# Attention probabilities leave PSUM in one copy, their split moves to SBUF, and each re-read head gets a place of its own

## The chip, the cores and the metric

The kernel runs on one core of one Trainium2 chip. The metric is the device time of one execution in microseconds (us). A core has TensorE (PE in the profile: matmuls and transposes, results go to PSUM), VectorE (DVE), ScalarE (ACT), GpSimd (POOL, which works from SBUF) and SyncE (SP, which here only starts transfers). Each engine has an instruction queue of its own and works through it in order; semaphores tie the queues together.

## The reference

One layer of a decoder trunk in float32, for 1024 tokens of width 1024. The part that matters here is the mixer: sixteen heads of 64 columns, eight with dilated sliding windows and eight with a forget gate, all of them causal.

```python
h = rmsnorm(x, g_mix)
z = h @ w_in                                    # q, k, v of 16 heads, and a gate
s = einsum('bqhd,bkhd->bhqk', q, k) * scale + bias   # bias: ALiBi and dilation, or c[t] - c[s]
p = softmax(s)                                  # causal
y = einsum('bhqk,bkhd->bqhd', p, v)
x = x + concat(y of all heads) @ w_out
...
x = x + cross_attention(rmsnorm(x, g_xattn), rmsnorm(mem, g_mem))
x = x + relu(rmsnorm(x, g_mlp) @ w_up)**2 @ w_down
y = rmsnorm(x, g_final)
```

## The kernel before

Every float32 product is made of three products in the format fp32r: both operands are split into a rounded part (hi) and a rest (lo), and hi x hi, hi x lo and lo x hi are added up in PSUM. Usually ACT makes the rounded part by a copy and DVE the rest by a subtraction (`lo_part`, L1228, one line for all rests).

The heads are worked off in eight pairs (`pair_pe`, `pair_act`, `pair_dve`, `pair_pool`, p = 0 to 7). A pair has 16 steps; step u has one head and one block of 128 queries, with n = KEY_BLOCKS[u] blocks of 128 keys: 1, 2, 1, 2, 7, 8, 3, 4, 7, 8, 3, 4, 5, 6, 5, 6. One list of events, `pair_steps`, is written out by hand and gives the order for all the engines; each engine does its part of every event. For a step u the list has:

- QK: PE's scores for step u+1 into psS[(u+1) % 2] (`scores`, L642 and L643); DVE adds the mask, writes S and its row maximum (L1351).
- T: PE transposes S of step u, exponentiated by then, back into psS[u % 2] (L714). ACT copies it, rounded, to pT_hi (L1058), then does exp of step u+1 (L1027). DVE subtracts pT_hi from PSUM into pT_lo (L1400, booked at L1228). Only then may PE write the next scores into this psS buffer: QK of u+2 waits for pT_lo (L718).
- VT, in steps 6 and 10: transposes of the next pair's V, split by ACT (L1032) and DVE. Scores(8) and scores(12) wait for these.
- PV, in even steps from 2 on for the query tile that ended two steps before, and for the last tile at the end of step 15: products of pT_hi and pT_lo with V (L759). ACT copies one half of the result (o_low, L1072), DVE adds the other (y_out, L1378), POOL stores it in y_rows in HBM (L585) and waits for it to land.
- tile: a tile of the next pair's projections is evacuated, for Q and K by four copies on ACT (L1004) and two instructions on DVE (L1277, L1280). "last" is the sixth such tile, in step 0 of the next pair.
- G: some of the 144 projection products of the next pair (L631), with which PE fills its time. `gaps()` estimates the room of each step and spreads them by it.
- RT, in step 15: the row sums are transposed and inverted, and POOL stores them in inv_rows.

Pair 7 has no next pair, so no G. In its steps 2 to 8 (Y_STEPS) the finished heads of pairs 0 to 6 are read back (`y_load`, L515): SP loads y_raw and its reciprocals y_inv into one of two buffers, POOL multiplies (L599), ACT rounds into act_hi (L1050), DVE writes the rest into act_lo. In the steps after that, 42 products of the output projection (P, L694) are made for two token tiles. After pair 7, 84 more of them are made for four tiles while the last head is read back.

In pairs 1, 3 and 5 the mask is reloaded before the next pair's first step; SP starts it behind a weight load (L489 to L491), and DVE waits for it before QK of step 15.

Of the kernel before, what the change touches and what calls it, by code (L numbers as in the profile page):

```python
# [32 lines left out]
P = 128  # L33
T = 1024
# [7 lines left out]
PAIRS = 8  # L42
STEPS = 16
# [35 lines left out]
def gaps():  # L79


    room = []
    for u in range(STEPS):
        n, n1 = KEY_BLOCKS[u], KEY_BLOCKS[(u + 1) % STEPS]
        scores = 0.24 * (1 + (n1 > 4)) + 0.11 * n1
        outputs = 0.12 * 2 * PT_SIZE[u // 2 - 1] / 2 if u % 2 == 0 and u else 0.0
        room.append(max(0.3, 1.1 + 0.3 * n - outputs) + max(0.0, 0.3 + 0.11 * n1 - scores))
    return room


def pair_steps(has_next):
# [11 lines left out]
    done = early = 0  # L103
    complete = None
    for u in range(STEPS):
# [9 lines left out]
        if u and u % 2 == 0:  # L115
            order.append(("PV", u // 2 - 1))
# [13 lines left out]
        if not has_next:  # L130
            if u in Y_STEPS:
                order.append(("Y", Y_STEPS.index(u)))
            if u > Y_STEPS[-1]:
                upto = round(EARLY_PRODUCTS * (u - Y_STEPS[-1]) / (STEPS - 1 - Y_STEPS[-1]))
                while early < upto:
                    t, r0 = divmod(early, Y_PRODUCTS)
                    r1 = min(Y_PRODUCTS, r0 + upto - early)
                    order.append(("P", t, r0, r1))
                    early += r1 - r0
# [20 lines left out]
Y_STEPS = (2, 3, 4, 5, 6, 7, 8)  # L160
Y_PRODUCTS = 3 * (PAIRS - 1)
EARLY_PRODUCTS = 2 * Y_PRODUCTS
# [4 lines left out]
def hybrid_layer(nc, x, mem, g_mix, w_in, b_forget, w_out, g_xattn, g_mem, w_xq, w_xk, w_xv, w_xo,  # L167
# [55 lines left out]
    pT_lo = at("pT_lo", [P, PT_BLOCKS, P], f32r, 75)  # L223
    S = at("S", [P, S_BLOCKS * P], f32, 86)
# [4 lines left out]
    y_raw = [at(f"y_raw{i}", [P, T], f32, 98 + 8 * i) for i in range(2)]  # L229
    y_inv = [at(f"y_inv{i}", [P, T], f32, 102 + 8 * i) for i in range(2)]  # L230
# [39 lines left out]
    with ExitStack() as ctx:  # L270
# [42 lines left out]
        tr_done = sem("tr_done")  # L313
        pT_hi_done = sem("pT_hi_done")
# [5 lines left out]
        inv_done = sem("inv_done")  # L320
        inv_free = sem("inv_free")
        inv_stored = sem("inv_stored")
        y_free = sem("y_free")
        y_stored = sem("y_stored")
        y_loaded = [sem(f"y_loaded{i}") for i in range(2)]
# [103 lines left out]
        def _(sp):  # L429
# [85 lines left out]
            def y_load(k):  # L515

                i = k % 2
# [4 lines left out]
                if k >= 2:  # L522
                    sp.wait_ge(y_lo, k - 1)
                sp.dma_start(y_raw[i][:], y_rows[k]).then_inc(y_loaded[i], 16)
# [49 lines left out]
        def _(pool):  # L574
            pool.sem_inc(y_free, 2)
            pool.sem_inc(inv_free, 1)

            def pair_pool(p, par, has_next):
                for ev in pair_steps(has_next):
                    kind, u = ev[0], ev[1]  # L580
                    if kind == "PV":
                        h, i = Q_TILES[u]
                        rows = y_rows[bass.ds(p, 1), h * HEAD:(h + 1) * HEAD, i * 2 * P:(i + 1) * 2 * P]
                        pool.wait_ge(o_out, p * N_Q_TILES + (u + 1))
                        pool.dma_start(rows.rearrange("o d n -> (o d) n"), y_out[u % 2][:]).then_inc(y_stored, 16)  # L585
                        pool.wait_ge(y_stored, p * (16 * N_Q_TILES) + 16 * (u + 1))
                        pool.sem_inc(y_free, 1)
                    elif kind == "RT":
# [20 lines left out]
        def _(pe):  # L609
# [97 lines left out]
            def pair_pe(p, par, has_next):  # L707
                for ev in pair_steps(has_next):
# [7 lines left out]
                    elif kind == "QK":  # L716
                        if u >= 2:
                            pe.wait_ge(pT_lo_done, p * 16 + (u - 1))  # L718
# [12 lines left out]
                    elif kind == "RT":  # L731
                        pe.wait_ge(pT_lo_done, p * 16 + 15)
# [222 lines left out]
        def _(act):  # L955
# [92 lines left out]
            def y_hi_out(k):  # L1048
                act.wait_ge(y_scaled, k + 1)
                nc.scalar.activation(act_hi[:, k, :], y_raw[k % 2][:], ACT.Copy).then_inc(y_hi, 1)  # L1050

            def pair_act(p, par, has_next, splits):
                for ev in pair_steps(has_next):
                    kind, u = ev[0], ev[1]
                    if kind == "T":
                        n = KEY_BLOCKS[u]
                        act.wait_ge(tr_done, p * 16 + (u + 1))
                        nc.scalar.activation(pt_places(pT_hi, u), psS[u % 2][:, 0:n * P].rearrange("p (b n) -> p b n", n=P),  # L1058
                                             ACT.Copy).then_inc(pT_hi_done, 1)
# [166 lines left out]
        def _(dve):  # L1226
# [410 lines left out]
```

## Time and profile before

| | |
|---|---|
| median of 3 runs | 1778.73 us (1778.67 to 1785.14) |
| profiled execution, its own time | 1784.1 us |
| its span | 1782.4 us |
| PE matmuls busy | 1639.2 us, 92% |
| DVE busy | 814.7 us, 46% |
| ACT busy | 618.7 us, 35% |
| POOL busy | 56.8 us, 3% |
| mean granted clock of TensorE | 0.972 |

The span runs from the first to the last instruction of the profiled execution; the rows of the trace belong to this execution and not to the median. The granted clock is a share of full speed (1 is 2.4 GHz, 0.5 is 1.2 GHz). The attention stage lies between about 78 and 684 us. Matmuls are pipelined, so their durations overlap; the distance from one start to the next tells what one costs.

### The profile page before, as it was taken

What the parts mean: (1) busy time and instruction counts of PE and PEld (TensorE: products, weight loads), DVE (VectorE), ACT (ScalarE), POOL (GpSimd) and SP (SyncE); (2) the same over time, 40 slices, a digit from 0 to 9 for tenths busy, and PEclk for the clock granted to TensorE, in tenths of its full rate; (3) what the DMA queues carried; (4) which work ended last, traced back from release to release, by engine and by line L of the source; (5) the groups of instructions that cost most, each with busy time, mean ns of one, the idle gap of its engine ahead of it and who ended that gap; (6) DMA issues with size and microseconds to landing.
All of it is one profiled execution on the core that took longest, in us unless ns stands there. A gap on an engine that the chain in (4) does not pass through costs nothing.

```text
span 1782.4 us, 21618 instructions
## 1 busy us (share of the span) xinstructions
PE 1639.2 (92%) x8024; PEld 1370.6 (77%) x8024; DVE 814.7 (46%) x1371; ACT 618.7 (35%) x1084; POOL 56.8 (3%) x84
## 2 busy tenths in 40 slices
PE   5998888979889459999999999999999999999997
PEld 4777777767777348798888788888888888888886
DVE  6455555555555443564245155342434242424235
ACT  5455545546455432442135034130303030303032
POOL 0000000000000221000000000000000000000000
PEclk9999999999999669999999999999999999999999
DMA  5011111011110435233110111120202020203012
GB/s 181 17 32 34 45 31 33 19 44 31 31 45 20 124 99 188 65 94 107 47 48 24 48 48 47 49 71 24 72 22 82 12 82 12 82 12 92 2 35 95
DMA packets 103538, 100.07 MB, mean 56 GB/s; under 512 B 5392, under 2 KB 87568, under 8 KB 103472
## 3 DMA queue, kind: packets, MB, share of 16 engines
q1 hardware_dynamic: 101184, 95.14, 17.4%
q0 software_dynamic: 2304, 4.26, 1.0%
q8 instruction: 31, 0.51, 0.1%
q14 instruction: 19, 0.16, 0.0%
HBM read 90.80 MB, written 9.11 MB: 56 GB/s over the span
## 4 chain that ended last, share of the span: by engine, by line
PE 73%; DVE 9%; ACT 8%; issue 5%; DMA 4%; POOL 1%; SPq 0%; DVEq 0%; ACTq 0%; POOLq 0%
PE psG L614 17%; PE psG L616 17%; PE psG L615 17%; PE psG L631 9%; DVE S L1351 2%; PE psS L714 2%; PE psS L642 2%; PE psO L759 2%; ACT khh L1004 2%; PE psS L643 2%; PE psS L885 1%; PE psS L694 1%; DVE w_lo L1228 1%; DVE pT_lo L1228 1%; ACT w_hi L959 1%
## 5 line engine op out<-in xcount | busy, mean ns | idle before, releaser
L614 PE MATMUL psG<-act_hi,w_hi 128*128 128x512 f32 x640 | 249.5, 390 | 0.0
L616 PE MATMUL psG<-act_hi,w_lo 128*128 128x512 f32 x640 | 249.0, 389 | 0.0
L615 PE MATMUL psG<-act_lo,w_hi 128*128 128x512 f32 x640 | 249.0, 389 | 0.0
L614 PE MATMUL psG<-w_hi,a_hi 128*128 128x512 f32 x512 | 200.1, 391 | 0.7
L615 PE MATMUL psG<-w_lo,a_hi 128*128 128x512 f32 x512 | 199.2, 389 | 0.0
L616 PE MATMUL psG<-w_hi,a_lo 128*128 128x512 f32 x512 | 199.2, 389 | 0.0
L1197 ACT ACTIVATE r_ff<-psG 128x512 f32<-128x512 f32 x64 | 38.3, 598 | 446.4 <-PE psG L616 446.4
L1228 DVE TENSOR_TENSOR w_lo<-raw,w_hi 128x1024 fp32r<-128x1024 f32 x126 | 154.1, 1225 | 68.7 <-ACT w_hi L1046 44.9
L1571 DVE TENSOR_TENSOR X<-X,psG 128x512 f32<-128x512 f32 x128 | 87.9, 687 | 212.8 <-PE psG L616 212.8
L1046 ACT ACTIVATE w_hi<-raw 128x1024 fp32r<-128x1024 f32 x104 | 108.8, 1049 | 146.0 <-PE psG L616 82.1
L631 PE MATMUL psG<-act_hi,w_hi 128*128 128x512 f32 x368 | 153.3, 417 | 5.4 <-DVE act_lo L1228 3.5
L631 PE MATMUL psG<-act_lo,w_hi 128*128 128x512 f32 x368 | 150.5, 409 | 0.0
L631 PE MATMUL psG<-act_hi,w_lo 128*128 128x512 f32 x368 | 149.9, 407 | 0.0
L642 PE MATMUL psS<-khh,qhl 128*128 128x512 f32 (+2 forms) x192 | 74.0, 386 | 81.9 <-DVE pT_lo L1228 64.6
L1351 DVE CUSTOM_DVE_ANT_0 S<-psS,mask 128x128 f32<-128x128 f32 (+7 forms) x128 | 96.8, 756 | 102.8 <-PE psS L643 87.3
L1058 ACT ACTIVATE pT_hi<-psS 128x128 fp32r<-128x128 f32 (+7 forms) x128 | 83.3, 651 | 163.2 <-PE psS L714 160.7
L616 PEld LDWEIGHTS psG<-act_hi,w_lo 128*128 128x128 f32 x640 | 120.1, 188 | 25.1
L615 PEld LDWEIGHTS psG<-act_lo,w_hi 128*128 128x128 f32 x640 | 120.2, 188 | 24.8
L614 PEld LDWEIGHTS psG<-act_hi,w_hi 128*128 128x128 f32 x640 | 120.1, 188 | 24.8
L1027 ACT ACTIVATE S<-S,row_max 128x128 f32<-128x128 f32 (+7 forms) x128 | 99.1, 774 | 77.0 <-DVE row_max L1351 76.4
L642 PEld LDWEIGHTS psS<-khh,qhl 128*128 128x128 f32 x192 | 38.5, 201 | 106.5 <-DVE pT_lo L1228 72.0
L614 PEld LDWEIGHTS psG<-w_hi,a_hi 128*128 128x128 f32 x512 | 96.1, 188 | 23.8 <-DVE a_lo L1228 4.1
(162 smaller groups left out, 2761.4 us busy)
## 6 DMA issues: line engine op xcount, KB each, us to landing
raw<-in_w_up_dram SPq DMA_DIRECT2D x32, 512.0 KB, 4.2
raw<-in_w_down_dram SPq DMA_DIRECT2D x32, 512.0 KB, 3.2
raw<-in_w_in_dram SPq DMA_DIRECT2D x22, 512.0 KB, 4.0
X<-in_x_dram SPq DMA_DIRECT2D x16, 512.0 KB, 8.2
y_rows<-y_out POOLq DMA_DIRECT2D x64, 64.0 KB, 1.9
raw<-in_w_out_dram SPq DMA_DIRECT2D x8, 512.0 KB, 3.8
y_raw<-y_rows SPq DMA_DIRECT2D x8, 512.0 KB, 3.5
y_inv<-inv_rows SPq DMA_DIRECT2D x16, 256.0 KB, 5.0
```

Source lines behind the costliest of these rows:

```text
L614: nc.tensor.matmul(dst, sh, mh, start=(k == 0), stop=False)
L615: nc.tensor.matmul(dst, sh, ml, start=False, stop=False)
L616: mm = nc.tensor.matmul(dst, sl, mh, start=False, stop=(k == n - 1))
L631: mm = nc.tensor.matmul(psG[j % 2][:], a, b, start=(r == 0), stop=(r == 23))
L642: nc.tensor.matmul(dst, qhl[par][h][:, rows_q], khh[par][h][:, keys], start=True, stop=False)
L1027: nc.scalar.activation(S_of(u), S_of(u), ACT.Exp, bias=row_max[:, u % 2:u % 2 + 1], scale=-1.0, accum_out=row_sum[par][:, at_:at_ + 1]).th ...
L1046: nc.scalar.activation(w_hi[slot][:], raw[i][:], ACT.Copy).then_inc(hi_done, 1)
L1058: nc.scalar.activation(pt_places(pT_hi, u), psS[u % 2][:, 0:n * P].rearrange("p (b n) -> p b n", n=P), ACT.Copy).then_inc(pT_hi_done, 1)
L1197: nc.scalar.activation(r_ff[:, j % 2, :], psG[j % 2][:], ACT.Relu).then_inc(relu_out, 1)
L1228: nc.vector.tensor_tensor(dst, src, hi.bitcast(f32), ALU.subtract).then_inc(sem_, 1)
L1351: nc.vector.tensor_tensor_reduce(out=S_of(u), in0=psS[u % 2][:, 0:n], in1=mask[:, T - n:T], scale=-1.0, scalar=3.0e38, op0=ALU.add, op1=AL ...
L1571: nc.vector.tensor_tensor(X[:, t, cs], X[:, t, cs], psG[half][:], ALU.add).then_inc(tile_out, 1)
```

## The change

- T: ACT copies the transposed probabilities whole, in float32, to pT_all. Scores of step u+2 wait for this copy alone. DVE then rounds pT_all to pT_hi, from SBUF, and POOL subtracts pT_hi from pT_all in place (pT_lo has the same address).
- PV comes a step later, in odd steps from 3 on; the seventh query tile's thus in step 15, ahead of the eighth's.
- `gaps()` follows that, and the last step is given 2.0 more of room. The products of steps 0 to 15 go from 6, 8, 5, 8, 12, 16, 2, 10, 10, 16, 1, 11, 7, 13, 6, 13 to 6, 7, 7, 5, 14, 13, 9, 2, 13, 12, 8, 2, 11, 9, 11, 15.
- POOL no longer waits for a y_out store right behind it: the buffer is freed in a later step (`y_freed`), for the last two tiles at the end of the pair. ACT's o_low waits for the y_out before it.
- Pair 7: Y_STEPS becomes 4, 6, 8, 9, 11, 13, 14. Each head has its own y_raw in the place of act_lo's rows for it, so the rest is written in place; y_inv has four buffers. The 42 early products come six at a time, in the step after each Y.

```diff
-        outputs = 0.12 * 2 * PT_SIZE[u // 2 - 1] / 2 if u % 2 == 0 and u else 0.0
+        outputs = 0.12 * 2 * PT_SIZE[u // 2 - 1] / 2 if u % 2 and u > 2 else 0.0
         room.append(max(0.3, 1.1 + 0.3 * n - outputs) + max(0.0, 0.3 + 0.11 * n1 - scores))
+    room[-1] += 2.0
...
-        if u and u % 2 == 0:
+        if u > 2 and u % 2:
             order.append(("PV", u // 2 - 1))
...
-            if u > Y_STEPS[-1]:
-                upto = round(EARLY_PRODUCTS * (u - Y_STEPS[-1]) / (STEPS - 1 - Y_STEPS[-1]))
-                while early < upto:
-                    t, r0 = divmod(early, Y_PRODUCTS)
-                    r1 = min(Y_PRODUCTS, r0 + upto - early)
-                    order.append(("P", t, r0, r1))
-                    early += r1 - r0
+            if u - 1 in Y_STEPS:
+                k = Y_STEPS.index(u - 1)
+                for t in range(2):
+                    order.append(("P", t, 3 * k, 3 * k + 3))
...
-Y_STEPS = (2, 3, 4, 5, 6, 7, 8)
+Y_STEPS = (4, 6, 8, 9, 11, 13, 14)
...
+    pT_all = at("pT_all", [P, PT_BLOCKS, P], f32, 75)
...
-    y_raw = [at(f"y_raw{i}", [P, T], f32, 98 + 8 * i) for i in range(2)]
-    y_inv = [at(f"y_inv{i}", [P, T], f32, 102 + 8 * i) for i in range(2)]
+    y_raw = [at(f"y_raw{k}", [P, T], f32, 32 + 4 * k) for k in range(PAIRS)]
+    y_inv = [at(f"y_inv{i}", [P, T], f32, 98 + 4 * i) for i in range(4)]
...
+            def y_freed(p, u):
+                pool.wait_ge(y_stored, p * (16 * N_Q_TILES) + 16 * (u + 1))
+                pool.sem_inc(y_free, 1)
...
+                        if u == N_Q_TILES - 1:
+                            y_freed(p, u - 1)
                         pool.wait_ge(o_out, p * N_Q_TILES + (u + 1))
                         pool.dma_start(rows.rearrange("o d n -> (o d) n"), y_out[u % 2][:]).then_inc(y_stored, 16)
-                        pool.wait_ge(y_stored, p * (16 * N_Q_TILES) + 16 * (u + 1))
-                        pool.sem_inc(y_free, 1)
+                        if u == N_Q_TILES - 1:
+                            y_freed(p, u)
+                    elif kind == "T":
+                        pool.wait_ge(pT_hi_done, p * 16 + (u + 1))
+                        nc.gpsimd.tensor_tensor(pt_places(pT_lo, u), pt_places(pT_all, u), pt_places(pT_hi, u).bitcast(f32),
+                                                ALU.subtract).then_inc(pT_lo_done, 1)
+                        if u >= 4 and u % 2 == 0:
+                            y_freed(p, u // 2 - 2)
...
                         if u >= 2:
-                            pe.wait_ge(pT_lo_done, p * 16 + (u - 1))
+                            pe.wait_ge(pT_all_done, p * 16 + (u - 1))
...
-                        nc.scalar.activation(pt_places(pT_hi, u), psS[u % 2][:, 0:n * P].rearrange("p (b n) -> p b n", n=P),
-                                             ACT.Copy).then_inc(pT_hi_done, 1)
+                        nc.scalar.activation(pt_places(pT_all, u), psS[u % 2][:, 0:n * P].rearrange("p (b n) -> p b n", n=P),
+                                             ACT.Copy).then_inc(pT_all_done, 1)
...
                         act.wait_ge(pv_done, p * N_Q_TILES + (u + 1))
+                        if u:
+                            act.wait_ge(o_out, p * N_Q_TILES + u)
...
-                        dve.wait_ge(pT_hi_done, p * 16 + (u + 1))
-                        lo_part(pt_places(pT_lo, u), psS[u % 2][:, 0:n * P].rearrange("p (b n) -> p b n", n=P),
-                                pt_places(pT_hi, u), pT_lo_done)
+                        dve.wait_ge(pT_all_done, p * 16 + (u + 1))
+                        nc.vector.tensor_copy(pt_places(pT_hi, u), pt_places(pT_all, u)).then_inc(pT_hi_done, 1)
```

## Rows read from the trace of the kernel before

**Rows 1.** All waits: who waited for whom, us in total, times, longest.
```profile
PE psS L642 <- DVE pT_lo L1228: 64.6, 30, 11.3
...
PE psO L759 <- DVE pT_lo L1228: 19.2, 8, 5.4
```

**Rows 2.** PE's waits from 227 to 300 us (pair 2).
```profile
PE psS L642 <- DVE V L1228: 2.4, 2, 1.5
PE psS L642 <- DVE pT_lo L1228: 2.4, 2, 2.1
PE psO L759 <- DVE pT_lo L1228: 1.2, 1, 1.2
```

**Rows 3.** PE's waits from 602 to 686 us (pair 7).
```profile
PE psS L642 <- DVE pT_lo L1228: 39.7, 7, 11.3
```

**Rows 4.** PE's timeline: start, us, line, out<-in, shape, count, idle before and releaser.
```profile
97.07 0.39 PE L631 MATMUL psG<-act_hi,w_lo 128*128 128x512 f32 x1
...
99.12 0.39 PE L631 MATMUL psG<-act_hi,w_lo 128*128 128x512 f32 x1
...
270.07 0.36 PE L759 MATMUL psO<-pT_hi,V 128*128 128x256 f32 x1
...
271.99 0.44 PE L631 MATMUL psG<-act_hi,w_hi 128*128 128x512 f32 x1
273.38 0.50 PE L642 MATMUL psS<-khh,qhl 128*128 128x512 f32 x1 [0.95 <-DVE V L1228]
```

**Rows 5.** PE's timeline, scores(3) of pair 2 and of pair 3.
```profile
233.78 0.39 PE L642 MATMUL psS<-khh,qhl 128*128 128x256 f32 x1 [2.10 <-DVE pT_lo L1228]
...
303.75 0.39 PE L642 MATMUL psS<-khh,qhl 128*128 128x256 f32 x1 [2.10 <-DVE pT_lo L1228]
```

**Rows 6.** Groups by line: count | busy us, mean ns of one | idle before.
```profile
L1027 ACT ACTIVATE S<-S,row_max 128x128 f32<-128x128 f32 (+7 forms) x128 | 99.1, 774 | 77.0 <-DVE row_max L1351 76.4
L1351 DVE CUSTOM_DVE_ANT_0 S<-psS,mask 128x128 f32<-128x128 f32 (+7 forms) x128 | 96.8, 756 | 102.8 <-PE psS L643 87.3 <-DMA mask<-const_masks_dram 11.2 <-DMA bias_rows<-gate_e 2.8
L1228 DVE TENSOR_TENSOR pT_lo<-psS,pT_hi 128x128 fp32r<-128x128 f32 (+7 forms) x128 | 96.6, 755 | 28.1 <-ACT pT_hi L1058 27.2
...
L1058 ACT ACTIVATE pT_hi<-psS 128x128 fp32r<-128x128 f32 (+7 forms) x128 | 83.3, 651 | 163.2 <-PE psS L714 160.7 <-DMA bias_rows<-gate_e 1.8
...
L1004 ACT ACTIVATE khh<-psG 64x512 fp32r<-64x512 f32 x64 | 37.8, 591 | 3.1 <-PE psG L631 2.4
...
L1072 ACT ACTIVATE o_low<-psO 64x256 f32<-64x256 f32 x64 | 24.4, 382 | 25.0 <-PE psO L759 23.6
...
L599 POOL TENSOR_TENSOR y_raw<-y_raw,y_inv 128x1024 f32<-128x1024 f32 x8 | 18.6, 2339 | 16.0 <-DMA y_rows<-y_out 8.5 <-DMA y_inv<-inv_rows 7.5
...
L1339 DVE CAST cum_hi<-cum 8x1024 fp32r<-8x1024 f32 x1 | 0.7, 682 | 0.0
```

**Rows 7.** DVE's timeline in pair 2, step 0: the last tile's rest.
```profile
231.67 1.39 DVE L1280 TENSOR_TENSOR klb<-psG,khh 64x512 fp32r<-64x512 f32 x2 [2.76 <-ACT khh L1004]
```

**Rows 8.** DVE's timeline at the end of pair 1.
```profile
223.04 0.29 DVE L1351 CUSTOM_DVE_ANT_0 S<-psS,mask 128x128 f32<-128x128 f32 x1 [3.59 <-DMA mask<-const_masks_dram]
```

**Rows 9.** PE's timeline, the last V products of pairs 6 and 7.
```profile
585.26 0.39 PE L759 MATMUL psO<-pT_hi,V 128*128 128x256 f32 x1 [0.27 <-DVE pT_lo L1228]
...
682.21 0.39 PE L759 MATMUL psO<-pT_hi,V 128*128 128x256 f32 x1 [0.41 <-DVE pT_lo L1228]
```

**Rows 10.** POOL's and DVE's timelines; y_raw's instructions with min/median/max ns.
```profile
600.14 4.64 POOL L599 TENSOR_TENSOR y_raw<-y_raw,y_inv 128x1024 f32<-128x1024 f32 x2 [1.79 <-DMA y_rows<-y_out]
...
603.59 2.28 DVE L1228 TENSOR_TENSOR act_lo<-y_raw,act_hi 128x1024 fp32r<-128x1024 f32 x1 [6.06 <-ACT act_hi L1050]
...
L1228 DVE TENSOR_TENSOR act_lo<-y_raw,act_hi x8: 1218/1226/2279, 603.6 to 697.6; 128x1024 fp32r<-128x1024 f32 x8
```

**Rows 11.** PE in stretches of 10 us: us, busy (instructions), granted clock, DMA.
```profile
230.00:240.00 10.00, 7.90 (x33) 0.83 0.22 59
...
300.00:310.00 10.00, 7.16 (x35) 1.00 0.26 66
```

More of the change, by code:

```diff
@@ L102, in pair_steps @@
     order = []
-    done = early = 0
+    done = 0
     complete = None
@@ L156 @@
 Q_LAST = ((0, 0), (1, 0), (0, 1), (1, 1))
-Y_STEPS = (2, 3, 4, 5, 6, 7, 8)
+Y_STEPS = (4, 6, 8, 9, 11, 13, 14)
 Y_PRODUCTS = 3 * (PAIRS - 1)
-EARLY_PRODUCTS = 2 * Y_PRODUCTS
 VT_STEPS = (6, 10)
@@ L313, in hybrid_layer @@
         tr_done = sem("tr_done")
+        pT_all_done = sem("pT_all_done")
         pT_hi_done = sem("pT_hi_done")
@@ L320, in hybrid_layer @@
         inv_done = sem("inv_done")
+        inv_stored = sem("inv_stored")
+        y_stored = sem("y_stored")
+        y_free = sem("y_free")
         inv_free = sem("inv_free")
[L322 to L325, printed above, removed]
+        y_loaded = [sem(f"y_loaded{i}") for i in range(4)]
         y_scaled = sem("y_scaled")
@@ L515, in y_load @@
             def y_load(k):
-                i = k % 2
+                i = k % 4
                 sp.wait_ge(y_stored, 16 * N_Q_TILES * (k + 1))
@@ L521, in y_load @@
                     sp.wait_ge(tile_done, body_tile(PAIRS - 1, -1))
-                if k >= 2:
-                    sp.wait_ge(y_lo, k - 1)
-                sp.dma_start(y_raw[i][:], y_rows[k]).then_inc(y_loaded[i], 16)
+                if k >= 4:
+                    sp.wait_ge(y_scaled, k - 3)
+                sp.dma_start(y_raw[k][:], y_rows[k]).then_inc(y_loaded[i], 16)
                 for h in range(2):
@@ L597, in y_scale @@
             def y_scale(k):
-                pool.wait_ge(y_loaded[k % 2], 48 * (k // 2 + 1))
-                nc.gpsimd.tensor_tensor(y_raw[k % 2][:], y_raw[k % 2][:], y_inv[k % 2][:], ALU.mult).then_inc(y_scaled, 1)
+                pool.wait_ge(y_loaded[k % 4], 48 * (k // 4 + 1))
+                nc.gpsimd.tensor_tensor(y_raw[k][:], y_raw[k][:], y_inv[k % 4][:], ALU.mult).then_inc(y_scaled, 1)
             with pool.Fori(0, 3) as it:
@@ L731, in pair_pe @@
                     elif kind == "RT":
-                        pe.wait_ge(pT_lo_done, p * 16 + 15)
+                        pe.wait_ge(pT_all_done, p * 16 + 15)
                         nc.tensor.transpose(psS[0][:, HALF:HALF + P], row_sum[par][:], ident[:]).then_inc(sums_turned, 1)
@@ L1049, in y_hi_out @@
                 act.wait_ge(y_scaled, k + 1)
-                nc.scalar.activation(act_hi[:, k, :], y_raw[k % 2][:], ACT.Copy).then_inc(y_hi, 1)
+                nc.scalar.activation(act_hi[:, k, :], y_raw[k][:], ACT.Copy).then_inc(y_hi, 1)
             def pair_act(p, par, has_next, splits):
@@ L1362, in y_split @@
                 dve.wait_ge(y_hi, k + 1)
-                lo_part(act_lo[:, k, :], y_raw[k % 2][:], act_hi[:, k, :], y_lo)
+                lo_part(act_lo[:, k, :], y_raw[k][:], act_hi[:, k, :], y_lo)
             def pair_dve(it, p, par, has_next, splits):
```

## The prediction

> **What bounds the kernel now.** I read the list of waits first. PE's matmuls set the end, and in the attention stage, where the change lies, PE stands mostly for two things that DVE's pT_lo releases: the scores matmul that wants its psS buffer back, and the V products [rows 1]. The obvious reading is that some 84 us are to be had, since the change takes DVE out of both paths. So I looked where they lie. In pair 2, one of the seven pairs that have projection products, PE waits 6 us: 2.4 for pT_lo at scores, 2.4 for V, which the change leaves alone, and 1.2 at the last V products [rows 2]. Pair 7, with no projection products, holds 39.7 of the 64.6 us [rows 3]. Two stages, then, and two sums. PE's timeline shows what lies between the waits: a projection product starts every 0.228 us (97.07 to 99.12, nine intervals) and the sixteen V products of a large tile, 270.07 to 271.99, take 0.12 us each [rows 4]. From one scores(3) to the next, pair 2 lasts 69.97 us [rows 5].
>
> **What each part costs.** In a step u with n key blocks the chain is transposes T(u), ACT's copy, DVE's subtraction, scores(u+2). The subtraction (0.755 us in the mean, n = 4.5) leaves it; ACT's copy stays, only its target is new (0.651) [rows 6]. DVE's copy from SBUF is not in the trace at this shape. Below it is bounded by the CAST, 0.68 us for 1024 columns, above by a subtraction, 1.2; I take the CAST, the same kind of operation: 0.4 us at n = 4.5. POOL's subtraction is bounded below by DVE's 0.755, above by POOL's multiplication of two SBUF operands, 2.34 us for 1024 columns; I take POOL's rate, 0.285 us a block, 1.3 us at n = 4.5 [rows 6]. That makes 20.5 us a pair (72 blocks), beside nine stores, in some 70 us: POOL is no bound. PV a step later covers its latency in steps 3 to 15, as a whole step of 3 to 5 us lies between. The new wait of ACT's o_low on the earlier y_out has a step of room, so nothing; if not, the pT copies behind it would be late. POOL's queue holds a y_out store behind each subtraction, but two buffers and a store freed a step later leave room.
>
> What is late next decides. *Steps 1 and 2.* Scores(3) stood 2.1 us for pT_lo(1), as DVE first did klb (231.67, 1.39 us) behind four copies of the last tile on ACT [rows 5, 7]. Now it goes 1.7 us earlier, but T(2) right behind it needs exp(2), which needs the max that follows the same klb. Gain 0.1.
>
> *Scores(8)*, the first V wait, 1.5 us. Its release comes from the V copies after exp(7) and isn't touched. What covers it is: PV(2), 1.92 us, leaves step 6, and by the new gaps() seven more products (2 to 9), 1.6 us, come in. The wait grows by 0.3.
>
> *Scores(12)*, the second, 0.95 us [rows 4]. From T(9) on, PV(4) (1.92) leaves, PV(3) (eight products, 0.96) enters, and products go from 17 to 20 (0.69): cover less by 0.27. And o_low of PV(3), 0.38 us [rows 6], now lies on ACT ahead of the Q tile's four copies, which DVE's tile rest, max(11), exp(11) and the V copies follow in a row. The wait grows by 0.7.
>
> *T(13)*, a new wait. The K tile is now evacuated in step 11, behind PV(4). From the end of PV(4): o_low 0.4, four copies 2.4, klb 1.4, max 1.0, exp 1.0, hops 0.5, together 6.7. PE has in that time two products, scores(13), T(12), eleven products and scores(14): 5.2. So 1.5.
>
> *PV(7)*, 1.2 us now. PV(6) (1.44 us) and two more products come ahead of it, and the tile's copies no longer stand before pT(15): the wait goes, with the 0.3 left at other scores.
>
> An even pair (0, 2, 4, 6) therefore changes by -1.2 - 0.3 - 0.1 + 0.3 + 0.7 + 1.5 = +0.9 us. In pairs 1, 3 and 5 the mask's reload holds DVE before max(16) (223.04) [rows 8], and PV(7) waits up to 5.4 us behind it [rows 1]. There the last term is another: after the mask come a copy of 0.5 and POOL's 1.75 us for six blocks, 0.15 of hops, against one subtraction of 0.95: +1.45. The Q tile's rest now also comes after the mask, and holds the next pair's first product by 0.4. The steps before bring +2.1 by the terms above, less PV(6) and one product (1.7), which now lie under the mask wait. Sum +2.3. The seven pairs: 4 x 0.9 + 3 x 2.3 = +10.5 us.
>
> *Pair 7*, from PV(7) of pair 6 (585.26) to its own (682.21), takes 97.0 us [rows 9]. Today the y blocks stall it: two buffers, so each load waits for an earlier block. With a place for each head the loads leave the chain. But POOL does the multiplication behind its subtraction, ACT's pT and DVE's max stand behind the block's copy and split, and all are in order. One y step then costs: copy 0.4, subtraction 1.3, multiplication 2.34, ACT's copy 1.05 (estimate, pT's rate at 1024 columns), split 1.23 [rows 10], max 0.76, exp 0.77, T 0.7 (estimate: 4.5 transposes at the lower clock, as PE is mostly idle there), pT 0.65: 9.2 us, with hops less overlap 9.3. Seven make 65. The nine other steps cost exp 0.77, T 0.7, pT 0.65 and 0.5 of hops and accumulator reads, 2.6 each: 23.4. Then three store issues ahead of a multiplication, 3, the w_out splits, 3, and the last copy and subtraction, 2.3: 96.7. I take 96: -1 us. Behind it, PV(7)'s store comes later by some 3 us, since POOL has the reciprocals' store and PV(6)'s first; the 84 products that follow (19 us) cover that, and it costs up to 3 if they don't.
>
> Sum: +10.5 - 1 = +9.5 us on the profiled execution's 1784.1 (span 1782.4) gives 1793.6; that execution lies 5.4 above the median of the runs shown, so I forecast 1788.
>
> Of a DVE operation beside POOL the trace shows this: DVE's y split, two SBUF operands, takes 1.23 us in the median and 2.28 at most; the first one started at 603.59, during POOL's second multiplication (the pair ran from 600.14 to 604.78), and ended 1.1 us after it [rows 10]. So one stands while the other runs. The Trainium skill (SBUF — State Buffer, Who interferes with whom) has this as an exclusive lock, which a copy in a two-port mode takes too; the trace agrees for the subtraction, and no run here shows the copy. By that rule the sum stays, as in pairs 0 to 6 the next copy or weight split comes after POOL has ended; without it, too.
>
> **The rivals.**
> *Pair 7 opens up* (faster). What speaks for it: today's stalls reach 11.3 us [rows 3], and my 9.3 takes every hop in order, with slow transposes. If POOL's subtraction is ready before the y block is wanted, a y step falls to 2.34 + 1.05 + 1.23 + 0.76 + 0.77 + 0.7 + 0.65 = 7.5; seven make 52.5, and with 26 of the 31.7 for the rest it is 78.5 in place of 97, -18.5. It decides from a y step below some 8 us on. With pairs at +5 to +10.5 the time is 1765 to 1771, with pairs at 0 1760; middle 1766. Against it: ACT and DVE stand for the block in any case.
> *The waits cancel* (no change): cover and chain come out even, pairs within 0.5 us: 1779.
> *The clock* (slower still). After the 2.1 us wait at 233.78 the granted clock over 230 to 240 is 0.83, that is 3.4 us at the lower level (1.2 GHz), 1.7 lost; after the same wait at 303.75 it stays at 1.00 (2.4 GHz) [rows 5, 11]. After 0.95 and 1.5 us pair 2 shows none. My two V waits become 1.8 and 1.65. If each draws such a stretch, 14 x 1.7 = 24 us less its part in the sum: 1803 to 1812.
> *POOL holds DVE further*: if also DVE's operations with one PSUM operand stand while POOL subtracts, y_out, the vT copy and the tile rests slip, some 1 us a pair on the path: 1795.
>
> **Chances.** Forecast 0.45 (own range 1781 to 1797: the pairs +3 to +18, pair 7 from -6 to +5); pair 7 opens up 0.22; cancel 0.15; clock 0.13; POOL holds DVE 0.05. A measurement of this kernel tells about 0.5%, 8.9 us, from no change. Faster: 0.22. Same: cancel, and 0.20 of the forecast's own, 0.35. Slower: 0.25 of the forecast, clock and hold, 0.43. The range 1766 to 1803 cuts half of the first rival and most of the clock's upper end.
>
> **What would show it.** Scores(u+2) released by ACT; PE's pT_lo waits gone in pairs 0 to 6; V waits near 1.8 and 1.65; T(2) and T(13) waiting for exp, some 1.6 and 1.5; after each mask PV(7) waiting for POOL; a pair of even number at 70.9. In pair 7 y splits 9 us apart or more, with ACT and DVE waiting for POOL. Wrong if T(13) and the V waits stay short, if the copy takes far from 0.4, or if pair 7 falls under 88 us.

## The result, and the profile after

The changed kernel takes 1795.97 us (median of 6 runs, 1791.90 to 1800.00), the kernel before, timed beside it, 1781.62 us (6 runs, 1778.67 to 1785.14): ratio 1.0077 [1.0061, 1.0093], slower by 11 to 17 us. The forecast was 1788.0, from the three runs then shown (median 1778.73). The profiled execution took 1794.41 us (span 1792.7), 10.3 us more than that of before; 9.5 were forecast. Between the medians the change costs 14.35 us, where the forecast's 1788 meant 9.3. The profiled execution of before lies 2.5 us above its median and that of after 1.6 below, so the profile's closer agreement is in part luck. By the landmarks of both timelines that difference divides so:

| stretch | forecast | profiled |
|---|---|---|
| to PV(7) of pair 6 (585.26 before, 592.27 after) | +10.5 | +7.0 |
| from there to PV(7) of pair 7 (96.95 before, 98.36 after) | -1 | +1.4 |
| behind it, to the end of the span | 0 | +1.9 |

All waits of the kernel after: who waited for whom, us in total, times, longest.

```profile
PE psS L726 <- ACT S L1039: 30.4, 27, 2.1
PE psG L706 <- DVE act_lo L1242: 29.0, 7, 7.1
PE psS L654 <- DVE V L1242: 25.0, 14, 1.9
PE psO L771 <- POOL pT_lo L595: 15.7, 4, 4.8
...
PE psS L654 <- ACT pT_all L1070: 8.5, 10, 2.3
```

The 64.6 us in which scores waited for pT_lo [rows 1] are gone, as the edit means. Three other waits have come: transposes for exp (30.4, was 2.1), early products for act_lo (29.0), and more for V (25.0, was 17.3 by the list of before). The groups by line show what the new operations cost (count, busy us, mean ns, then idle time before them).

```profile
L595 POOL TENSOR_TENSOR pT_lo<-pT_all,pT_hi 128x128 fp32r<-128x128 f32 (+7 forms) x128 | 181.4, 1419 | 378.1 <-DVE pT_hi L1414 365.9 <-DMA y_rows<-y_out 12.2
...
L1070 ACT ACTIVATE pT_all<-psS 128x128 f32<-128x128 f32 (+7 forms) x128 | 83.1, 649 | 156.8 <-PE psS L726 154.6 <-DMA bias_rows<-gate_e 1.6
...
L1414 DVE CAST pT_hi<-pT_all 128x128 fp32r<-128x128 f32 (+7 forms) x128 | 61.7, 482 | 40.4 <-ACT pT_all L1070 39.7
```

POOL's subtraction takes 1.42 us in the mean (estimate 1.3), DVE's copy 0.48 (estimate 0.4), ACT's copy as before. PE's timeline of pair 2 holds the four waits that the forecast had named (start us, us, then the instruction; in the brackets the wait and what ended it).

```profile
234.68 0.33 PE L726 MATMUL psS<-ident,S 128*128 128x128 f32 x1 [1.37 <-ACT S L1039]
...
254.56 0.50 PE L654 MATMUL psS<-khh,qhl 128*128 128x512 f32 x1 [1.79 <-DVE V L1242]
...
272.89 0.50 PE L654 MATMUL psS<-khh,qhl 128*128 128x512 f32 x1 [1.77 <-DVE V L1242]
...
282.50 0.87 PE L726 MATMUL psS<-ident,S 128*128 128x128 f32 x6 [1.47 <-ACT S L1039]
```

T(2) 1.37 (about 1.6 forecast), scores(8) 1.79 (1.8), scores(12) 1.77 (1.65), T(13) 1.47 (1.5). At the end of pair 1 the mask's max is followed in a row by copy, subtraction and PV(7):

```profile
222.22 0.29 DVE L1365 CUSTOM_DVE_ANT_0 S<-psS,mask 128x128 f32<-128x128 f32 x1 [6.21 <-DMA mask<-const_masks_dram]
...
222.44 0.56 DVE L1414 CAST pT_hi<-pT_all 128x768 fp32r<-128x768 f32 x1
...
223.07 1.80 POOL L595 TENSOR_TENSOR pT_lo<-pT_all,pT_hi 128x768 fp32r<-128x768 f32 x1 [8.14 <-DVE pT_hi L1414]
...
225.00 0.58 PE L771 MATMUL psO<-pT_hi,V 128*128 128x256 f32 x1 [4.71 <-POOL pT_lo L595]
```

In pair 7 one y step reads, on all engines:

```profile
616.29 2.34 POOL L611 TENSOR_TENSOR y_raw<-y_raw,y_inv 128x1024 f32<-128x1024 f32 x1 [2.59 <-DMA y_rows<-y_out]
...
618.66 1.06 ACT L1062 ACTIVATE act_hi<-y_raw 128x1024 fp32r<-128x1024 f32 x1 [5.78 <-POOL y_raw L611]
...
619.75 1.23 DVE L1242 TENSOR_TENSOR act_lo<-y_raw,act_hi 128x1024 fp32r<-128x1024 f32 x1 [4.96 <-ACT act_hi L1062]
...
621.03 0.79 PE L706 MATMUL psG<-w_hi,act_hi 128*128 128x512 f32 x1 [7.09 <-DVE act_lo L1242]
```

ACT stands 5.78 us for POOL, DVE 4.96 for ACT, PE 7.09 for DVE: one chain over four engines, and POOL is its head. In this first y step POOL in turn stood 2.59 us for a y_out store, issued at 608.06, to land.

### The profile page after: what moved, and what is told of

The parts are those of the page before. It is cut to its first block, busy times and chain, and to the rows that moved or that the text cites. A ratio compares the mean times of both kernels' runs of the same rounds, so it can differ in the third digit from the quotient of the medians.

```text
span 1792.7 us, 21896 instructions
## 1 busy us (share of the span) xinstructions
PE 1644.7 (92%) x8024; PEld 1378.9 (77%) x8024; DVE 780.2 (44%) x1371; ACT 618.2 (34%) x1084; POOL 237.7 (13%) x212
## 4 chain that ended last, share of the span: by engine, by line
PE 73%; issue 8%; ACT 7%; DVE 7%; DMA 2%; POOL 2%; DVEq 0%; SPq 0%; POOLq 0%; ACTq 0%
PE psG L626 17%; PE psG L628 17%; PE psG L627 17%; PE psG L643 8%; PE psO L771 4%; PE psS L726 2%; PE psS L654 1%; ACT khh L1016 1%; DVE S L1365 1%; PE psS L897 1%; PE psS L706 1%; POOL pT_lo L595 1%; ACT S L1039 1%; PE psS L655 1%; DMA y_rows<-y_out 1%
## 5 line engine op out<-in xcount | busy, mean ns | idle before, releaser
L595 POOL TENSOR_TENSOR pT_lo<-pT_all,pT_hi 128x128 fp32r<-128x128 f32 (+7 forms) x128 | 181.4, 1419 | 378.1 <-DVE pT_hi L1414 365.9
L1070 ACT ACTIVATE pT_all<-psS 128x128 f32<-128x128 f32 (+7 forms) x128 | 83.1, 649 | 156.8 <-PE psS L726 154.6
L726 PE MATMUL psS<-ident,S 128*128 128x128 f32 x576 | 91.6, 288 | 30.8 <-ACT S L1039 30.4
```

The costliest lines, as they stand in the source:

```text
L595: nc.gpsimd.tensor_tensor(pt_places(pT_lo, u), pt_places(pT_all, u), pt_places(pT_hi, u).bitcast(f32), ALU.subtract).then_inc(pT_lo_done, 1)
L726: mm = nc.tensor.transpose(psS[u % 2][:, b * P:(b + 1) * P], S_of(u)[:, b * P:(b + 1) * P], ident[:])
L1070: nc.scalar.activation(pt_places(pT_all, u), psS[u % 2][:, 0:n * P].rearrange("p (b n) -> p b n", n=P), ACT.Copy).then_inc(pT_all_done, 1)
```

## The experiments

Every kernel was timed in five rounds beside the kernel before, in three batches (e1 to e4, e5 to e8, e9 to e12; the kernel before took 1782.97, 1782.09 and 1782.27 us in the median); none leaves out any part of the computation. The table sets them together. "Six pairs" runs from T(2) of pair 1 to T(2) of pair 7, "pair 7" from T(2) to PV(7) there, both from the starts in the timelines. "Low" is the time between 85 and 600 us at the lower clock level, summed over windows of 1 us as (1 - granted clock) / 0.5.

| kernel | ratio to before | 95% interval | six pairs | pair 7 | low |
|---|---|---|---|---|---|
| before | 1 | | 435.8 | 88.3 | 41 |
| after | 1.0077 | 1.0061 to 1.0093 | 443.1 | 90.2 | 38 |
| e1 pair 7's part alone | 1.0029 | 1.0018 to 1.0040 | 433.7 | 94.1 | 37 |
| e2 DVE subtracts | 1.0016 | 1.0004 to 1.0027 | 443.0 | 84.0 | 41 |
| e3 V products early | 1.0077 | 1.0063 to 1.0091 | 440.5 | 93.2 | 38 |
| e4 rounding before the mask | 1.0068 | 1.0048 to 1.0088 | 442.3 | 89.2 | 50 |
| e5 POOL one block ahead | 0.9997 | 0.9984 to 1.0011 | 448.8 | 75.6 | 58 |
| e6 e2 and e3 together | 0.9976 | 0.9963 to 0.9988 | 431.9 | 85.4 | 50 |
| e7 mask in two transfers | 1.0045 | 1.0030 to 1.0059 | 439.8 | 92.6 | 38 |
| e8 e5, early products later | 0.9975 | 0.9960 to 0.9990 | 447.4 | 71.8 | 48 |
| e9 e1, stores' wait later | 0.9993 | 0.9980 to 1.0006 | 436.4 | 86.9 | 42 |
| e10 before, with e8's pair 7, e7 | 0.9903 | 0.9883 to 0.9924 | 429.6 | 76.2 | 39 |
| e11 e6, e8 and e7 | 0.9881 | 0.9854 to 0.9908 | 425.5 | 71.8 | 41 |
| e12 e8 and e7 | 0.9962 | 0.9946 to 0.9979 | 441.6 | 69.3 | 45 |

One execution's pairs are not the kernel's: in after, e5 and e8 pairs 0 to 6 have the same program, and read 443.1, 448.8 and 447.4. So a ratio decides, and the landmarks say where.

**e1.** Pair 7's part on the kernel before: places, buffers, steps, early products.

```diff
...
-Y_STEPS = (2, 3, 4, 5, 6, 7, 8)
+Y_STEPS = (4, 6, 8, 9, 11, 13, 14)
...
-    y_raw = [at(f"y_raw{i}", [P, T], f32, 98 + 8 * i) for i in range(2)]
+    y_raw = [at(f"y_raw{k}", [P, T], f32, 32 + 4 * k) for k in range(PAIRS)]
...
-                if k >= 2:
-                    sp.wait_ge(y_lo, k - 1)
+                if k >= 4:
+                    sp.wait_ge(y_scaled, k - 3)
...
```

> The kernel before, with one part of the change: a place for each re-read head, four reciprocal buffers, the changed kernel's y steps and early products. DVE still subtracts from PSUM and POOL only multiplies. My theory (in the changed kernel POOL's subtraction stands in line ahead of each y multiplication, so pair 7 doesn't shorten): pairs 0 to 6 as before, pair 7 from T(2) to its last V products some 78 us in place of 88.3, PE's waits for act_lo few, about 10 us less than the kernel before: ratio 0.994. Rival (the new y schedule itself holds the pair, whoever subtracts): 88 to 90 us, ratio 1.000 to 1.002. Rival (early products in step with the blocks stall PE): pair 7 above 92, ratio 1.003 and more.

Pair 7 took 94.1 us, and the time rose by 0.29%, some 5 us. My theory fell: without POOL's subtraction the pair is longer still. The numbers are those of the second rival, early products that stall PE (33.0 us for act_lo there). What makes the blocks late shows in POOL's waits in pair 7 (593 to 692 us):

```profile
POOL y_rows L582 <- DVE y_out L1375: 61.2, 8, 11.1
POOL y_raw L596 <- DMA y_rows<-y_out: 12.5, 6, 3.2
```

The multiplication of a block stands behind the landing of a y_out store (12.5 us), since in the kernel before POOL waits for each store right behind issuing it. e9 takes that up.

**e2.** The subtraction on DVE, behind its copy.

```diff
-                        pool.wait_ge(pT_hi_done, p * 16 + (u + 1))
-                        nc.gpsimd.tensor_tensor(pt_places(pT_lo, u), pt_places(pT_all, u), pt_places(pT_hi, u).bitcast(f32),
-                                                ALU.subtract).then_inc(pT_lo_done, 1)
...
                         nc.vector.tensor_copy(pt_places(pT_hi, u), pt_places(pT_all, u)).then_inc(pT_hi_done, 1)
+                        dve.wait_ge(pT_hi_done, p * 16 + (u + 1))
+                        nc.vector.tensor_tensor(pt_places(pT_lo, u), pt_places(pT_all, u), pt_places(pT_hi, u).bitcast(f32),
+                                                ALU.subtract).then_inc(pT_lo_done, 1)
```

> The changed kernel, with DVE doing the subtraction too (both operands in SBUF, behind its rounding copy); POOL has only stores and y multiplications. My theory (POOL's slow subtraction costs behind the mask and in pair 7): PV(7) after the mask 1 us earlier in three pairs, pair 7 shorter by 6 to 9 us, even pairs as changed: 9 us less than the changed kernel, ratio to the kernel before 1.003. Rival (POOL's part was hidden; the time lies in the order of the steps): within 3 us of the changed kernel, ratio 1.006 to 1.009. Rival (DVE is now the late one, max and klb come behind 12 us more a pair of DVE work): ratio 1.010 and more.

1.0016, so 11 us less than after, as the theory had it (9). Pair 7 is 6.2 us shorter; pairs 1, 3 and 5 (T(2) to T(2)) take 76.25, 76.00 and 76.45 in place of 77.34, 77.39 and 77.27, 1.1 us each (expected: 1). The forecast's 1.45 behind the mask can't be compared with this, since it counts DVE's copy too, which e2 keeps. Here too ACT stands for the multiplication in pair 7 (601 to 687 us), though POOL no longer subtracts:

```profile
ACT act_hi L1059 <- POOL y_raw L608: 21.9, 6, 5.1
```

**e3.** V products and gaps as before.

```diff
...
-        if u > 2 and u % 2:
+        if u and u % 2 == 0:
             order.append(("PV", u // 2 - 1))
...
```

> The changed kernel, with the V products back at the even steps and the gaps of the kernel before (stores freed a step later to match); rounding, subtraction and pair 7's blocks stay. My theory (moving the V products took cover from the V waits and put the K tile behind PV(4)): waits at scores(8) and scores(12) back to 1.5 and 1.0 in place of 1.8 and 1.8, T(13) waits under 0.3 in place of 1.5, no lower clock in pair 6; some 1 to 1.5 us less in each of seven pairs, 8 to 10 in all, ratio to the kernel before 1.002 to 1.004. Rival (POOL's 1.3 us subtraction can't be had within the step, so V products wait): V products wait 0.5 to 1.5 us for pT_lo in most steps, ratio 1.012 and more.

Waits of e3:

```profile
PE psO L768 <- POOL pT_lo L592: 34.2, 23, 6.5
...
PE psS L651 <- DVE V L1239: 17.3, 14, 1.6
...
PE psS L723 <- ACT S L1036: 15.2, 13, 2.1
```

V's waits are back to 17.3, T's halved, and what was won (25.0 - 17.3 + 30.4 - 15.2 = 22.9) was spent on V products waiting for POOL (34.2 in place of 15.7). The two mechanisms came as the theory and the rival each had said, and cancel (six pairs 2.6 us shorter, pair 7 3.0 longer): 1.0077 again, which is neither the theory's ratio nor the rival's.

**e4.** In pairs 1, 3 and 5 the copy of pT(15) goes ahead of the wait for the mask.

```diff
-                        if u == STEPS and splits and par == 1:
-                            dve.wait_ge(mask_loaded, it * 16 + 32)
-                        max_step(u, p * 16 + (u + 1))
+                        if not (u == STEPS and splits and par == 1):
+                            max_step(u, p * 16 + (u + 1))
...
+                        if u == STEPS - 1 and splits and par == 1:
+                            dve.wait_ge(mask_loaded, it * 16 + 32)
+                            max_step(STEPS, p * 16 + (STEPS + 1))
```

> The changed kernel, but in pairs 1, 3 and 5 DVE rounds pT(15) before it waits for the mask, so that POOL's subtraction and PV(7) no longer lie behind the mask. My theory (behind the mask come copy, POOL and hops, 3 us, in one row with PV(7)): PV(7)'s wait of 4.7 us falls to under 1 and goes in part to T(0), which waits for the mask's max and exp; 1.5 to 2.5 us less in each of the three pairs, 6 us in all, ratio to the kernel before 1.004 to 1.005. Rival (the mask sets the pair's end whatever the order): the same wait at T(0), ratio 1.007 to 1.009.

1.0068 is on the rival's side, though the interval reaches the theory's 1.005. PV(7) waits for POOL no more there, but PE's timeline has two waits in its place:

```profile
225.13 0.33 PE L726 MATMUL psS<-ident,S 128*128 128x128 f32 x1 [2.22 <-ACT S L1039]
...
229.23 0.79 PE L643 MATMUL psG<-act_hi,w_hi 128*128 128x512 f32 x1 [3.77 <-DVE qhl L1291]
```

T(0) waits 2.22 for the mask's exp, and the next pair's first product 3.77 for the Q tile's rest, which stands behind the mask on DVE. Pairs 1, 3 and 5 took 77.20, 75.81 and 76.63 us in place of 77.34, 77.39 and 77.27. To free one of the things behind the mask was worth 0.8 us a pair in place of 2, as the others stayed.

**e5.** POOL multiplies a block one y step early.

```diff
                     elif kind == "Y":
-                        y_scale(u)
+                        if u == 0:
+                            y_scale(0)
+                        if u + 1 < PAIRS - 1:
+                            y_scale(u + 1)
```

> The changed kernel with one move: POOL multiplies each y block one y step ahead of the step in which ACT copies it and DVE splits it (the first two together). My theory (2.36 us of multiplication and POOL's wait for the block lie in line with each y step): ACT's wait for the multiplication, 29 us in pair 7, falls under 8, PE's wait for act_lo under 15; pair 7 from T(2) to PV(7) 76 to 80 us in place of 90.2; ratio to the kernel before 1.000 to 1.002. Rival (copy, split and max in order hold pair 7 and the multiplication was beside them): 87 to 90 us, ratio 1.006 to 1.008. Rival (the loads of the y blocks hold it): POOL waits for the loads, ratio 1.004 to 1.007.

0.9997, 14 us less than after; pair 7 took 75.6 us. ACT's waits in pair 7 (602 to 692 us), first after, then e5:

```profile
ACT act_hi L1062 <- POOL y_raw L611: 29.0, 7, 5.8
```

```profile
ACT act_hi L1065 <- POOL y_raw L614: 6.1, 3, 5.1
```

Issuing POOL's multiplication one block early was worth as much as the whole loss of the change. It is not the subtraction ahead of it alone: without that, in e2, ACT still stood 21.9 us. PE's wait for act_lo fell to 19.1 us, not under 15 as expected. Four instructions of e5 show the price of POOL and DVE side by side:

```profile
644.05 2.09 POOL L595 TENSOR_TENSOR pT_lo<-pT_all,pT_hi 128x896 fp32r<-128x896 f32 x1 [0.97 <-DVE pT_hi L1417]
...
645.61 1.61 DVE L1245 TENSOR_TENSOR act_lo<-y_raw,act_hi 128x1024 fp32r<-128x1024 f32 x1 [1.65 <-ACT act_hi L1065]
...
646.10 3.37 POOL L614 TENSOR_TENSOR y_raw<-y_raw,y_inv 128x1024 f32<-128x1024 f32 x1
...
647.62 2.40 DVE L1417 CAST pT_hi<-pT_all 128x1024 fp32r<-128x1024 f32 x1
```

DVE's split, begun during POOL's subtraction, takes 1.61 us in place of 1.23. The multiplication, begun during the split, takes 3.37 in place of 2.34, and DVE's copy, begun during the multiplication, 2.40 in place of 0.69. So the copy stands as well as the subtraction, and POOL stands for DVE too; in after no block's split was held (1.23 us each), and it was 14 us slower.

**e6.** e2 and e3 together.

> The two earlier experiments together: V products at the steps and with the gaps of the kernel before, and DVE subtracting from SBUF behind its copy. My theory (with the V products early, what was won at the V waits and T(13), 22.9 us of waits in all, went into 34 us of waits for POOL's pT_lo; DVE's shorter subtraction gives half of these back): V products wait under 18 us in all, pairs 1 to 6 some 1 us each shorter than with either edit alone; ratio to the kernel before 0.996 to 0.999. Rival (DVE's order is the limit: max and copies come behind the subtraction): T waits for exp grow again, ratio 1.001 to 1.004.

0.9976, in the band, with V products waiting 25.3 us and not under 18: I had the sum and missed the part. Less than before by 2 to 7 us.

**e7.** The mask in two transfers.

```diff
...
-                        sp.dma_start(mask[:], masks_c[bass.ds(turn, 1), :, :].rearrange("o p n -> (o p) n")).then_inc(mask_loaded, 16)
+                        sp.dma_start(mask[:, T - 256:T], masks_c[bass.ds(turn, 1), :, T - 256:T].rearrange("o p n -> (o p) n")).then_inc(mask_loaded, 16)
+                        sp.dma_start(mask[:, 0:T - 256], masks_c[bass.ds(turn, 1), :, 0:T - 256].rearrange("o p n -> (o p) n")).then_inc(mask_rest, 16)
...
+                        if u == 4 and par == 0:
+                            dve.wait_ge(mask_rest, it * 16 + 16)
```

> The changed kernel, with the mask's reload in two transfers: the last 256 columns first, which the next pair's first four steps use, the other 768 behind it with a semaphore of its own. My theory (behind each of three masks lie max, DVE's copy, POOL's subtraction and PV(7), so what the reload is shorter the pair is shorter): DVE's mask wait falls from 6.2 to 3 to 4 us, PV(7)'s from 4.7 to 2 or less, 2 to 3 us less in each of pairs 1, 3 and 5; 6 to 9 us less than the changed kernel, ratio to the kernel before 1.003 to 1.004. Rival (a transfer's fixed time sets the wait, not its size): no change, 1.007 to 1.008. Rival (the rest of the mask comes late for the step that needs it): a new wait at the fifth scores of pairs 2, 4 and 6.

1.0045, some 6 us less than after, the low end of what was expected. The list of transfers (KB each, median us from issue to landing):

```profile
mask<-const_masks_dram SPq DMA_DIRECT2D x4, 384.0 KB, 5.1
...
mask<-const_masks_dram SPq DMA_DIRECT2D x4, 128.0 KB, 3.9
```

The whole mask, 512 KB in one transfer, took 5.1 us in after, and a quarter of that size still takes 3.9; DVE's wait at the end of pair 1 fell from 6.21 to 4.94, not to 3 or 4, and no wait came at the fifth scores.

**e8.** e5, and the early products of a block one step later, the last behind PV(7).

```diff
...
-            if u - 1 in Y_STEPS:
-                k = Y_STEPS.index(u - 1)
+            if u - 2 in Y_STEPS:
+                k = Y_STEPS.index(u - 2)
...
```

> As the kernel with POOL's multiplication one block ahead, and the early products of a block one step later too (the last ones behind PV(7)). My theory: PE in order stands for act_lo with the next scores behind it, so what is left of that wait after POOL's move goes; PE's wait for act_lo under 3 us, pair 7 another 3 to 6 us shorter, ratio 0.997 to 1.000. Rival (PE's stand covers nothing, since T and scores wait for DVE in any case): same time as with POOL's move alone, the wait turned into one for exp.

0.9975, pair 7 another 3.8 us shorter. PE's wait for act_lo, 19.1 us in e5, is gone from the pair; the waits for exp grew from 4.5 to 12.4 us and those for pT_all from 3.3 to 9.8, together less.

**e9.** e1, with the stores' wait moved a step later as the change does.

```diff
...
-                        pool.wait_ge(y_stored, p * (16 * N_Q_TILES) + 16 * (u + 1))
-                        pool.sem_inc(y_free, 1)
+                        if u == N_Q_TILES - 1:
+                            y_freed(p, u)
+                    elif kind == "T":
+                        if u >= 3 and u % 2:
+                            y_freed(p, (u - 3) // 2)
```

> The kernel with pair 7's part alone (first experiment), and one move more: POOL no longer waits for a y_out store right behind issuing it, but a step later, as in the changed kernel. My theory (in that experiment pair 7 grew by 5.8 us as the multiplication of the next y block stood behind the store's landing, 12.5 us of waits on POOL): these waits fall under 4 us, pair 7 from T(2) to PV(7) 82 to 87 us in place of 94.1; ratio to the kernel before 0.997 to 0.999. Rival (copy and split in line with max hold it, not the store): 91 to 94 us, ratio 1.001 to 1.003.

0.9993, pair 7 86.9 us, both at the upper end of what I had expected; POOL's multiplications wait 4.7 us for stores in place of 12.5. So in e1 the store's landing held the blocks.

**e10 to e12.** The parts that helped, on the kernel before (e10), with DVE's subtraction and early V products (e11), and on the changed kernel with POOL's subtraction (e12).

> The kernel before, with DVE's subtraction from PSUM as it was, and for pair 7: a place per re-read head, the stores' wait a step later, POOL's multiplication one block ahead, early products one step after the block's split; and the mask's reload in two transfers. My theory (pair 7 is held by what lies in line with a y block, not by who releases psS): pair 7 from T(2) to PV(7) 70 to 75 us in place of 88.3, the masks 1.3 us each; 17 to 21 us less than before, ratio 0.988 to 0.991. Rival (the early release of psS by ACT is what let pair 7 shorten in the two experiments with POOL ahead): 80 us and more, ratio 0.993 to 0.997.

> The changed kernel with all that helped: DVE subtracts from SBUF, V products at the steps and with the gaps of the kernel before, POOL's multiplication one block ahead, early products a step later, the mask in two transfers. By the sum of the separate results (0.9976 with the first two; pair 7 from 85.4 to some 70 us; masks 4 to 5 us): ratio 0.986 to 0.990. Against the kernel before with the same pair 7: if ACT's early release of psS is worth anything in pairs 0 to 6, this one is 3 to 6 us faster; if the waits only change places, they are equal within 2 us or this one is slower by the copy's 6 us a pair on DVE.

> The changed kernel (POOL subtracts, V products a step later) with POOL's multiplication one block ahead, early products a step later, and the mask in two transfers. By the sum of the separate results (0.9975 and 5 to 6 us for the masks): ratio 0.994 to 0.995. If POOL's subtraction and the later V products cost nothing once pair 7 is mended, it equals the version with DVE's subtraction and early V products; by my theory it stays 8 to 14 us behind that.

e10 0.9903: pair 7 took 76.2 us, just over the band, and shortens without ACT's release of psS. e11 0.9881 is the best, 1760.75 us (median of 6). Its pairs 2 and 4 take 68.99 us each, e10's 69.86 and 69.91; but e10's lie at a granted clock of 0.98 and e11's at 1.00. e10's pair 0, at 1.00, takes 69.36. So ACT's early release is worth about 0.4 us in such a pair when DVE subtracts, by one execution of each. The intervals of e10 and e11 overlap, so the whole difference (1766.30 against 1760.75) isn't settled. e12, with POOL subtracting and the V products late, came at 0.9962 in place of 0.994 to 0.995, and stays 14 us behind e11, the upper end of my 8 to 14.

## Why the prediction was right, and where not

The sign and most of the named waits came as forecast, and the time lies in the forecast's own range. The cost, 14.35 us between the medians, is 5 more than forecast. One step of the prediction failed, that the added waits make an even pair 0.9 us longer; and in the profile the two stages are off in opposite directions.

*The pairs.* Forecast +0.9 in an even pair and +2.3 in an odd one. Three kernels have the pairs of before (before, e1, e9: 435.8, 433.7, 436.4, mean 435.3) and three those of after (443.1, 448.8, 447.4, mean 446.4). The difference is 11.1 us for six pairs (2.3 in an odd pair, 1.0 in pairs 2 and 4, 2.3 in pair 6), where the forecast's terms make 9.6. The four waits named came within 0.25 us of their forecast. How the 11.1 us come about is another matter. In the profile of after the odd pairs (1, 3, 5) grew by 1.34, 2.31 and 0.89 us (mean 1.5, forecast 2.3), pair 6 by 3.67 (68.95 to 72.62), and the even pairs 2 and 4 didn't grow at all: 69.23 and 69.21 us, before 69.98 and 69.38. Pairs 0 and 4, which have the full clock throughout in both profiles, show it best (before, then after: us, busy us of PE, PEld, DVE, ACT and POOL, granted clock, DMA):

```profile
88.77:158.12 69.35, 62.22 (x355) 52.26 (x354) 39.57 (x80) 39.23 (x78) 4.88 (x9) 1.00 0.12 32
379.18:448.56 69.38, 62.30 (x355) 52.25 (x354) 39.58 (x80) 39.22 (x78) 4.70 (x9) 1.00 0.12 31
```

```profile
88.08:157.34 69.26, 61.80 (x353) 52.60 (x354) 35.53 (x80) 39.30 (x78) 26.77 (x24) 1.00 0.13 32
381.30:450.51 69.21, 61.76 (x353) 52.57 (x353) 35.52 (x80) 39.30 (x78) 26.63 (x24) 1.00 0.12 31
```

PE's idle time in pair 4 grew by 0.4 us (7.08 to 7.45) where the forecast's sum said 0.9, and its busy time fell by 0.5 (62.30 to 61.76), which hides that; so the pair is 0.2 shorter. Why the same products take a little less is open. In e5 pairs 2 and 4 take 72.99 and 72.95, at a granted clock of 0.93. So the mean of +1.0 in these two pairs, which looks like the forecast's 0.9, comes from executions with stretches at the lower clock, and its agreement is luck.

*The clock.* I gave it 0.13 as a rival of its own; it is a part of the difference between executions. In after, each of pairs 1, 3 and 5 has a stretch at the lower level right behind the wait at scores(8) (1.77 us at 195.66 and 342.33), where before had none. Windows after, then before, in the same columns:

```profile
195.00:202.00 7.00, 6.34 (x36) 6.09 (x36) 2.35 (x6) 2.91 (x6) 1.28 (x2) 0.76 0.00 0
342.00:349.00 7.00, 6.67 (x37) 6.36 (x38) 2.02 (x6) 3.23 (x7) 1.61 (x2) 0.76 0.00 0
```

```profile
195.00:202.00 7.00, 6.04 (x39) 5.20 (x38) 4.30 (x10) 3.53 (x8) 0.52 (x1) 1.00 0.04 9
342.00:349.00 7.00, 6.20 (x38) 5.53 (x39) 3.85 (x9) 2.90 (x7) 0.52 (x1) 1.00 0.04 9
```

0.76 over 7 us is 3.4 us at 1.2 GHz, as in [rows 11]. But behind the same waits in pairs 2 and 4 there is none in after and some in e5, and the sums over all pairs are 41 us before and 38 after. Over the two sets of three kernels the low time is 40 and 48 us: half of 8, some 4 of the 11.1 us, may be the clock's. That is read from six executions and not shown by an experiment.

*Pair 7.* Forecast 96 us between the two PV(7), measured 98.36. The step count holds: DVE's first split begins at 619.75, the last at 686.63, 66.9 us for six y steps and four others; by the forecast's 9.3 and 2.6 they make 66.2. What lies ahead of the first split and behind the last (27.5 and 4.0) is 31.5, where the forecast left 29.8: this is the term that was mis-sized. A stall there that I had not counted is POOL's, whose store at 602.25 stood 6.81 us for the store before it, with the subtractions of T(0) to T(3) behind it and PE's first V products behind these:

```profile
602.25 0.53 POOL L590 DMA_DIRECT2D y_rows<-y_out  x1 [6.81 <-DMA y_rows<-y_out]
...
605.75 0.55 PE L771 MATMUL psO<-pT_hi,V 128*128 128x256 f32 x1 [1.48 <-POOL pT_lo L595]
```

No experiment took that alone away, so it isn't shown that these 1.48 us are the 1.7. The rival "pair 7 opens up" had the stage right and the condition wrong. It asked for POOL's subtraction to be ready early; without that subtraction (e2) the pair shortened by 6.2 us, and with the multiplication one block ahead (e5) by 14.6. What held the pair was the multiplication's place in POOL's order, in line with each y step.

*Places for the blocks.* "With a place for each head the loads leave the chain" was too simple: they left it, and a store's landing took their place in e1 (+5.8 us in pair 7). The changed kernel has the later wait of e9 in it, and still two stores held POOL in its pair 7, by 6.81 us (602.25) and 2.59 (616.29).

*POOL holds DVE further* is refuted for the operations that were looked at. In after a max (one operand in PSUM, one in SBUF) begins within a subtraction:

```profile
115.38 2.10 POOL L595 TENSOR_TENSOR pT_lo<-pT_all,pT_hi 128x896 fp32r<-128x896 f32 x1 [1.71 <-DVE pT_hi L1414]
...
117.13 0.56 DVE L1365 CUSTOM_DVE_ANT_0 S<-psS,mask 128x384 f32<-128x384 f32 x1 [1.84 <-PE psS L655]
```

It takes 0.56 us, as it does where POOL is idle; y_out (one operand in PSUM, one in SBUF) takes 0.27 us within a subtraction and outside. The Trainium skill (SBUF — State Buffer, Who interferes with whom) says that a DVE instruction with at most one SBUF input outside the two-port modes doesn't contend, and that whoever issues first holds the shared ports for its whole instruction; the trace agrees with both, the second by e5's 2.40 and 3.37 us. What did stand is DVE's work with two operands in SBUF. The prediction put the weight splits of pairs 0 to 6 behind POOL's end, but nine of them began within a subtraction:

```profile
142.50 1.57 POOL L595 TENSOR_TENSOR pT_lo<-pT_all,pT_hi 128x640 fp32r<-128x640 f32 x1 [1.85 <-DVE pT_hi L1414]
...
143.73 1.43 DVE L1242 TENSOR_TENSOR w_lo<-raw,w_hi 128x1024 fp32r<-128x1024 f32 x1 [1.32 <-ACT w_hi L971]
```

The nine took 1.32 to 1.50 us in place of 1.23, 1.7 us in all; whether any of that reached the end of a pair isn't shown.

*Behind pair 7* +1.9 us against 0: from PV(7) to the span's end the runs vary from 1098.2 to 1104.6 us without a pattern that follows the edits. Open.

## What to carry to other kernels

When a stage's longest wait is taken away, cost the next release in line, and find it by instruction order: here V's copies, exp behind a tile's rest and the mask stood ready, and 64.6 us of waits bought nothing. An engine that gets new work runs it in order with its old work; look at what the old work fed (POOL's multiplications headed a chain over four engines) and issue that ahead, which cost a few lines and returned 14 us. Test the parts of a bundled change one by one: here POOL's subtraction cost 11 us (e2), and the later V products with their gaps 7 more once DVE subtracts (e2 against e6). The kernel that is 1.2% faster than before (e11) owes most of that to moves which the change didn't have: the multiplication one block ahead, the early products later and the mask in two transfers, on top of the change's places and stores for pair 7, give 1.0% without ACT's early release (e10). What that release adds, with DVE subtracting, isn't settled.

## What the runs showed that I had not expected

The lock between POOL and DVE costs in both directions (1.61, 3.37 and 2.40 us in a row), and even so the kernel that runs into it is the faster one. A wait of 1.8 us at the same place was followed by a stretch of 3.4 us at the lower clock in some pairs and by none in others of the same program, and executions with identical pairs differ by up to 5.7 us over six of them. A mask transfer of a quarter of the size took 3.9 us in place of 5.1.
